# Both blocks' sums first at each boundary, a selection by blocks, and moved buffers in a two-layer trunk kernel

## The edit

At boundaries 0 and 2 VectorE and GpSimd take the order post 0, post 1, norm 0, norm 1, as at boundary 1; ScalarE's squares keep their order there. The first dense slab is cast and subtracted ahead of boundary 0, and the first expert slab is cast ahead of boundary 2; the latter's subtraction goes behind the selection. The dense stage's WH and WL buffers are turned by one. The last unit's activations go to parts of HTH and HTL. GpSimd's memsets of layer 1 wait for the second norm (`xn_done`), not for its root. `high_mix(0)` goes behind the copies of the heads. Router, selection and the transposes ahead of them work block by block, in other banks. The counts of filler matmuls differ.

```diff
...
-        boundary = [[(post, i + (not post), b) for post, b in
-                     (((True, 0), (True, 1), (False, 0), (False, 1)) if i == 1 else
-                      ((True, 0), (False, 0), (True, 1), (False, 1)))] for i in range(3)]
-        norm_order = [(False, 0, 0), (False, 0, 1)] + sum(boundary, []) + [(True, 3, 0), (True, 3, 1)]
+        both = [(True, 0), (True, 1), (False, 0), (False, 1)]
+        turns = [(True, 0), (False, 0), (True, 1), (False, 1)]
+        square_order = [(False, 0, 0), (False, 0, 1)]
+        norm_order = [(False, 0, 0), (False, 0, 1)]
+        for i in range(3):
+            square_order += [(post, i + (not post), b) for post, b in (both if i == 1 else turns)]
+            norm_order += [(post, i + (not post), b) for post, b in both]
+        norm_order += [(True, 3, 0), (True, 3, 1)]
...
-            return 2 * norm_order.index((post, i, b)) + h + 1
+            if i == 3 and post:
+                return 2 * len(square_order) + 2 * h + b + 1
+            return 2 * square_order.index((post, i, b)) + h + 1
...
+        def down_in(u):
+            return (HTH[:, 0:2, :], HTL[:, 0:2, :]) if u == DENSE_UNITS - 1 else (DAH, DAL)
+        def block_of(n):
+            return bank[n][:, :].rearrange("p (k t) -> p k t", k=4)
         def ht_before(i):
...
                     if b:
-                        if i == 2:
-                            for _ in range(halves):
-                                zero_bank(5, T)
-                        else:
-                            fill(halves)
+                        fill(halves)
                     pe.wait_ge(xn_done, TB * i + b + 1)
...
-                for _ in range(15 if l else 8):
+                for _ in range(11 if l else 8):
                     zero_bank(0, T)
-                norm_transpose(2 * l, 4 * l)
+                norm_transpose(2 * l)
...
             def dense():
-                fill(2)
-                norm_transpose(1, 12)
+                fill(10)
+                norm_transpose(1)
                 fill(2)
...
                     pe.wait_ge(slabs_used, BASE_DENSE + m + 1)
-                    hi, lo = WH[:, m % NSPLIT, :], WL[:, m % NSPLIT, :]
+                    hi, lo = WH[:, (m + 1) % NSPLIT, :], WL[:, (m + 1) % NSPLIT, :]
                     if kind == "d":
                         pe.wait_ge(dal_d, u + 1)
+                        dah, dal = down_in(u)
                         wh = hi.rearrange("p (j n) -> p j n", j=2)
...
                             for j in range(2):
-                                for n, (x_, w_) in enumerate(((DAH, wh), (DAH, wl), (DAL, wh))):
+                                for n, (x_, w_) in enumerate(((dah, wh), (dah, wl), (dal, wh))):
                                     for c in range(2):
...
                     for k in range(KT):
-                        if b == 0:
-                            ht_ready(3, k)
-                            if k == 0:
-                                ht_ready(3, 1)
-                        t = nc.tensor.matmul(bank[0][:, b * NE:(b + 1) * NE], HT[:, k, b * P:(b + 1) * P], rt[:, k, :],
+                        pe.wait_ge(ht_a if k >= 4 else ht_v, 4 * ht_before(3) + b + 1)
+                        t = nc.tensor.matmul(bank[6 + b][:, 0:NE], HT[:, k, b * P:(b + 1) * P], rt[:, k, :],
                                              start=k == 0, stop=k == KT - 1)
-                t.then_inc(lg_ps, 1)
-                fill(5)
-                pe.wait_ge(sel_done, 1)
+                    t.then_inc(lg_ps, 1)
+                for _ in range(3):
+                    zero_bank(5, T)
+                pe.wait_ge(sel_done, TB)
                 dst = bank[3]
...
             def experts():
-                fill(4)
-                norm_transpose(3, 13)
+                fill(11)
+                for b in range(TB):
+                    pe.wait_ge(xn_done, TB * 3 + b + 1)
+                    for k in range(KT):
+                        at = (k % 4) * P
+                        t = nc.tensor.transpose(bank[2 * b + k // 4][:, at:at + P], XN[:, b, k * P:(k + 1) * P], ident)
+                        if k % 4 == 3:
+                            t.then_inc(ht_tr, 1)
                 routing()
...
                 load_gain(i)
-                for post, _, b in boundary[i]:
+                for post, b in both if i == 1 else turns:
                     if post:
...
                         square_x(i + 1, b)
-                        if b == 0 and meanwhile:
-                            meanwhile()
+                if meanwhile:
+                    meanwhile()
...
+                if i == 3:
+                    for b in range(TB):
+                        act.wait_ge(ht_tr, 4 * i + 2 * b + 2)
+                        nc.scalar.copy(HT[:, 4:8, b * P:(b + 1) * P], block_of(2 * b + 1)).then_inc(ht_a, 1)
+                    return
                 gain = par(i // 2, "g_ffn" if i % 2 else "g_mix")
...
                     act.wait_ge(ht_tr, 4 * i + k // 2 + 1)
-                    if i == 3:
-                        nc.scalar.copy(HT[:, k, :], bank[k // 2][:, (k % 2) * T:(k % 2 + 1) * T]).then_inc(ht_a, 1)
-                        continue
                     nc.scalar.activation(HT[:, k, :], bank[k // 2][:, (k % 2) * T:(k % 2 + 1) * T], ACT.Identity,
...
                     act.wait_ge(dm_used, m - NSPLIT + 1)
-                nc.scalar.copy(WH[:, m % NSPLIT, :], RING[:, (BASE_DENSE + m) % NSLOT, :]).then_inc(dh_done, 1)
+                nc.scalar.copy(WH[:, (m + 1) % NSPLIT, :], RING[:, (BASE_DENSE + m) % NSLOT, :]).then_inc(dh_done, 1)
...
                 t.then_inc(sg_done, 1)
-                high_mix(0)
                 copy_head(4)
...
                 copy_head(7)
+                high_mix(0)
                 squares_out(0)
...
                     act.dma_start(GF, g_pre[:, :]).then_inc(gf_in, 16)
-                between(2 * l, None if l else lambda: high(0))
+                if l:
+                    high_part(0, 1)
+                else:
+                    high(0)
+                between(2 * l, None if l else lambda: high(1))
...
-                high(1)
                 gain = par(0, "g_ffn")
...
                 load_gain(3)
-                for n in range(1, NSPLIT + 1):
+                for n in range(2, NSPLIT + 1):
                     high_part(0, n)
...
                     v = STAT[:, 4 + b:5 + b]
-                    pool.wait_ge(sq_done, half_squares(post, i, b, 1) + (i == 3 and post and b == 0))
+                    pool.wait_ge(sq_done, half_squares(post, i, b, 1))
                     nc.gpsimd.tensor_scalar(v, STAT[:, 2 * b:2 * b + 1], STAT[:, 2 * b + 1:2 * b + 2], EPS, ALU.add, ALU.add)\
...
-            def mixer(l):
-                if l == 0:
-                    rstd(norm_order[0:2])
-                rstd(boundary[2 * l])
             def ones_rows(l):
...
             ones_rows(0)
-            mixer(0)
-            rstd(boundary[1])
-            pool.wait_ge(rstd_done, norm_count(False, 2, 1))
+            rstd(norm_order[0:10])
+            pool.wait_ge(xn_done, TB * 2 + 2)
             ones_rows(1)
-            mixer(1)
+            rstd(norm_order[10:14])
             pool.wait_ge(xg_zero, 16 * NE)
...
+                if i == 3:
+                    for b in range(TB):
+                        dve.wait_ge(ht_tr, 4 * i + 2 * b + 1)
+                        nc.vector.tensor_copy(HT[:, 0:4, b * P:(b + 1) * P], block_of(2 * b)).then_inc(ht_v, 1)
+                    return
                 gain = par(i // 2, "g_ffn" if i % 2 else "g_mix")
...
                     dve.wait_ge(ht_tr, 4 * i + k // 2 + 1)
-                    if i == 3:
-                        nc.vector.tensor_copy(HT[:, k, :], bank[k // 2][:, (k % 2) * T:(k % 2 + 1) * T]).then_inc(ht_v, 1)
-                        continue
                     TS(HT[:, k, :], bank[k // 2][:, (k % 2) * T:(k % 2 + 1) * T], gain[:, k:k + 1], None, ALU.mult)\
...
-            def between(i, meanwhile=None):
-                for post, _, b in boundary[i]:
+            def between(i):
+                for post, b in both:
                     if post:
                         gain_out(i, b)
-                        if b and meanwhile:
-                            meanwhile(0)
                         add_out(i, b, TMP)
-                        if b and meanwhile:
-                            meanwhile(1)
                     else:
...
                     dve.wait_ge(dh_done, m + 1)
-                    TT(WL[:, m % NSPLIT, :], RING[:, (BASE_DENSE + m) % NSLOT, :], WH[:, m % NSPLIT, :].bitcast(F32),
-                       ALU.subtract).then_inc(slabs_used, 1)
+                    TT(WL[:, (m + 1) % NSPLIT, :], RING[:, (BASE_DENSE + m) % NSLOT, :],
+                       WH[:, (m + 1) % NSPLIT, :].bitcast(F32), ALU.subtract).then_inc(slabs_used, 1)
...
                     dve.wait_ge(prod_d, u + 1)
-                    if u:
+                    if 0 < u < DENSE_UNITS - 1:
```

(36 more changed lines are left out.)

## The computation

```python
for i in range(DEPTH):                       # two layers, 256 tokens of width 1024, float32
    h = rmsnorm(x, norm_mix_pre[i])
    proj = h @ w_in[i]
    # forgetting attention (8 heads), causal pooling (4 windows), diagonal complex scan (16 groups)
    mixed = concatenate([rmsnorm(attn, ...), rmsnorm(pool, ...), rmsnorm(ssm, ...)])
    x = x + rmsnorm(mixed @ w_out[i], norm_mix_post[i])
    h = rmsnorm(x, norm_ffn_pre[i])
    if i % 2 == 0:
        f = (silu(h @ wg) * (h @ wu)) @ wd                       # FFN_DIM 2816
    else:
        top_v, top_i = top_k(h @ router, 2); gates = softmax(top_v)
        f = sum over 8 experts of gate_e * swiglu(h, wg[e], wu[e], wd[e])   # EXPERT_DIM 3584
    x = x + rmsnorm(f, norm_ffn_post[i])
```

## Where the time went without the edit

| | |
|---|---|
| time, median of 3 runs | 1441.02 us (1439.16 to 1441.35) |
| the profiled execution's own time | 1440.14 us |
| its span | 1438.3 us |
| busy: PE, DVE, ACT, POOL | 98%, 86%, 61%, 3% |
| granted clock of PE | 0.994 |
| a dense or trunk slab, issue to landing, median of 57 | 4.9 us |
| subtraction of an expert slab on DVE (L1876), mean of 335 | 2.289 us |
| cast of an expert slab on ACT (L1269), mean of 336 | 1.909 us |

### Profiler output for the unedited kernel

How to read it: one execution, slowest core, us unless ns; L and a number is a source line. 1 busy time by engine, 2 the same in 40 slices (tenths; PEclk the granted TensorE clock), 3 DMA queues, 4 the chain that set the end, 5 groups by cost and what they waited for, 6 DMA issues and landing times.

```text
span 1438.3 us, 17524 instructions
## 1 busy us (share of the span) xinstructions
PE 1410.7 (98%) x7044; PEld 1175.4 (82%) x7044; DVE 1233.2 (86%) x1273; ACT 884.1 (61%) x805; POOL 43.6 (3%) x51
## 2 busy tenths in 40 slices
PE   8999999999999999999999999999999999999997
PEld 6878999987878788888888888888888888888875
DVE  7986576645885999999999999999999999999997
ACT  4264444323264677777777777777777777777764
POOL 1001000002000200000000000000000000002000
PEclk9999999999999999999999999999999999999999
DMA  9506645541206799999999999999999999999991
GB/s 379 184 29 261 222 177 191 190 161 59 89 1 278 312 418 367 377 400 364 377 401 365 373 387 380 362 385 397 354 377 408 362 379 398 388 364 384 421 365 72
DMA packets 70679, 437.16 MB, mean 304 GB/s; under 512 B 7312, under 2 KB 15536, under 8 KB 20160
## 3 DMA queue, kind: packets, MB, share of 16 engines
q1 hardware_dynamic: 67616, 425.42, 76.6%
q10 hardware_dynamic: 1824, 6.36, 1.1%
q0 software_dynamic: 1152, 4.19, 0.7%
HBM read 424.90 MB, written 11.04 MB: 303 GB/s over the span
## 4 chain that ended last, share of the span: by engine, by line
PE 65%; issue 30%; POOL 2%; DVE 1%; DMA 1%; ACT 1%; SPq 0%; POOLq 0%; DVEq 0%; ACTq 0%
PE bank L915 37%; PE bank L889 18%; PE bank L561 2%; PE bank L948 1%; PE bank L568 1%; POOL RSTD L1363 1%; POOL STAT L1356 1%; PE bank L878 0%; DMA y_scratch<-YE 0%; DMA X<-x 0%; PE bank L846 0%; PE bank L713 0%; POOL YB L1398 0%; DVE WL L1876 0%; PE bank L528 0%
## 5 line engine op out<-in xcount | busy, mean ns | idle before, releaser
L1876 DVE TENSOR_TENSOR WL<-RING,WH 128x2048 fp32r<-128x2048 f32 x335 | 765.7, 2289 | 54.4 <-ACT WH L1269 44.3
L1269 ACT CAST WH<-RING 128x2048 fp32r<-128x2048 f32 x336 | 641.2, 1909 | 255.0 <-PE bank L915 192.2
L915 PE MATMUL bank<-WH,XGH 128*128 128x512 f32 x896 | 360.4, 402 | 0.8 <-DVE WL L1876 0.8
L915 PE MATMUL bank<-WH,XGL 128*128 128x512 f32 x896 | 350.8, 392 | 0.0
L915 PE MATMUL bank<-WL,XGH 128*128 128x512 f32 x896 | 349.2, 390 | 0.0
L915 PEld LDWEIGHTS bank<-WH,XGL 128*128 128x128 f32 x896 | 168.1, 188 | 37.3
L915 PEld LDWEIGHTS bank<-WH,XGH 128*128 128x128 f32 x896 | 168.2, 188 | 32.9 <-DVE WL L1876 1.4
L915 PEld LDWEIGHTS bank<-WL,XGH 128*128 128x128 f32 x896 | 168.7, 188 | 32.2
L889 PE MATMUL bank<-WH,ATH 128*128 128x512 f32 x448 | 138.6, 390 | 0.1
L889 PE MATMUL bank<-WL,ATH 128*128 128x512 f32 x448 | 138.3, 389 | 0.0
L889 PE MATMUL bank<-WH,ATL 128*128 128x512 f32 x448 | 138.2, 389 | 0.0
(11 more groups left out here) (275 smaller groups left out, 1431.1 us busy)
## 6 DMA issues: line engine op xcount, KB each, us to landing
RING<-w_moe SPq DMA_DIRECT2D x336, 1024.0 KB, 6.9
RING<-w_trunk SPq DMA_DIRECT2D x57, 1024.0 KB, 4.9
xg_scratch<-CST SPq DMA_DIRECT2D x8, 512.0 KB, 6.5
XT<-xg_scratch SPq DMA_DIRECT2D x7, 512.0 KB, 7.7
y_scratch<-YE ACTq DMA_DIRECT2D x7, 512.0 KB, 7.5
GB<-g_post ACTq DMA_DIRECT2D x4, 512.0 KB, 4.7
PAR<-params SPq DMA_DIRECT2D x1, 1920.0 KB, 13.9
CST<-consts SPq DMA_DIRECT2D x1, 1032.0 KB, 15.7
```

Source lines behind the costliest of these rows:

```text
L915: t = nc.tensor.matmul(bank[u % 2][0:SLOTS, :], x_[:, kt, :], w_[:, k, :], start=kt == 0 and o == 0, stop=kt == KT - 1 and o == 2)
L1269: nc.scalar.copy(WH[:, (n - 1) % NSPLIT, :], RING[:, (BASE_MOE + n - 1) % NSLOT, :]).then_inc(wh_done, 1)
L1876: TT(WL[:, (n - 1) % NSPLIT, :], RING[:, (BASE_MOE + n - 1) % NSLOT, :], WH[:, (n - 1) % NSPLIT, :].bitcast(F32), ALU.subtract).then_inc(s ...
```

## Forecast, written ahead of the run

From about 471 us the experts keep TensorE fed; ahead of them the longest chain through all engines sets the pace. Terms -2.2 -1.4 -1.55 +1.1 +0.9 -0.5 sum to -3.7 us: 1437.3 us, range 1434.3 to 1440.3.

## Measured

The kernel needs nearly the same time, 0.31% more.

The change made the kernel slower: 1444.79 us (median of 10 runs, 1443.78 to 1447.55) against 1440.9 us before (median of 10, 1439.16 to 1441.92). The ratio is 1.0031, with a 95% interval of 1.0022 to 1.0040. The forecast was 1437.3 us, and the time lies above its range of 1434.3 to 1440.3.

What follows compares the result with a forecast made beforehand.

Steps and rivals of the forecast that it cites:

- +0.9 for the cast of the first expert slab: Layer 1: the cast of the slab, landed near 440 us, takes back about 0.9 us of the mixer's gain.
- -0.5 for the selection by blocks: Last boundary: one-hot from 467.22 to about 464.5 us, but VectorE's added subtraction leaves the third slab's only 0.5 us gained.
- sentence on the other side: Slabs' casts land later, fewer fillers lower the clock, both boundaries lose 3 us each: 1444 us; slower by over 0.2%: 0.06.
- The sums were to come 1.4 us earlier: Last boundary: the sums come 1.4 us earlier, ahead of the selection by blocks.
- The early terms: Stages ahead of the last boundary: mixers -2.2, dense activations -1.4, norm beside the memset -1.55, first boundary +1.1 us.
- Mixers, forecast -2.2 us: Both mixers: TensorE's 1.85 us wait for the turned heads' copies shrinks as a cast comes later, 1.1 us a layer.
- First boundary, forecast +1.1 us: First dense slab's cast and subtraction stand ahead; block 0 begins 3.4 us late, the second norm 1.1 us late.
- Last dense activations, forecast -1.4 us: End of the dense stage: TensorE's 1.4 us wait for the last activations goes with another buffer.
- Norm beside the memset, forecast -1.55 us: Layer 1: VectorE's second norm, 2.30 us beside GpSimd's memset, takes 0.75 us once the memset waits: 1.55 us gained.

## Afterwards

### Why the prediction was wrong

The time went the other way than forecast, 1444.79 us against 1437.3. The main cause lies at the last boundary and the start of the experts, for which the forecast had +0.4 us in all: +0.9 for the cast of the first expert slab, which now stands ahead of the boundary, and -0.5 for the selection by blocks and what follows on VectorE. With the last boundary and all behind it put back alone the kernel took 1438.81 us, 5.98 us less. Two things hold 5.15 of these 5.98 us: TensorE's clock fell for want of filler matmuls (2.96 us when mended alone), and VectorE's gate weights stood in front of a slab (3.24 us alone). The other 2 us of the miss are early gains that did not come.

**The first cause: filler matmuls were taken away, and TensorE's clock fell.** The change's counts of filler matmuls leave TensorE idle at the last boundary, 2.3 and 1.1 us ahead of the two blocks' transposes. The granted clock was then 0.50 from about 453 to 470 us, some 17 us, where the kernel before had 0.50 for 6.6 us. With filler put back at the last boundary alone the kernel took 1441.83 us, 2.96 us less. At the first two boundaries the same lack let the clock fall in some executions; filler there brought 2.55 us in a kernel that otherwise kept the change's early parts (1438.81 to 1436.26 us). How much of these 2.55 us the kernel after itself loses is not shown: its profiled execution had the clock fall at the first boundary only, and took 0.3 us more there than the kernel with filler. The forecast named a lower clock only in its sentence on the other side, at a price of 1444 us, and gave a slower kernel a chance of 0.06; it left the clock out of its sum and never held the fillers' length against the new waits. That 1444 lies near the measured time is in part luck. The sentence had the casts landing late and 3 us lost at each of two boundaries; the first dense slab's cast began at 118.38 us, earlier than its reading of 119.1, and the first boundary lost 0.9 us, the last one nearly 6. The trace before held a measure for the fillers: at boundary 1, which had this order of norms already, fifteen fillers (6.64 us) reached up to the first transposes, where the change has eleven (4.9 us at this clock).

The Trainium skill, page "TensorE: Matmul & The Clock Gate", section "Part 1: The HAM clock gate", puts it so: "the default state is throttled, and activity releases the throttle". By that rule the trace agrees: at the falls told here TensorE had idled (2.3 us, 1.9 us) or worked in narrow matmuls (the router's, 8 columns wide, before the fall at 458.7 us in the kernel before).

**The second cause: the gate weights stood in front of a slab.** The change moves VectorE's gate weights (2.1 us) from a wait, which was 2.50 us long in the kernel after, to the stretch between the gathered halves and the third expert slab. TensorE waited 1.89 us for that slab, and its clock fell again for about 3.4 us. With the gate weights back in front of the gathered half the kernel took 1441.55 us, 3.24 us less; with that and the filler at the last boundary, 1439.64 us, 5.15 us less. The forecast saw that this slab would wait on VectorE. The step that failed is its term of -0.5 us: the one-hot was to come 2.7 us earlier and the first slab's subtraction of 2.3 us to take back all but 0.5 of that. Counted from the mixer's last matmul, so that the early gains are left out, the third slab's subtraction began 5.7 us later than before (33.69 us against 27.98). Three things are read from the traces, the first two in part the same microseconds:

- The sums were to come 1.4 us earlier. But the load of the post norm's gain stood behind the cast of the first expert slab on ScalarE, VectorE's first product waited for it (6.47 us, to 440.59 us), and the last norm began 8.07 us behind the mixer's last matmul instead of 7.58, so 0.5 us later. How much of that is the load and how much the new order was not measured.
- The one-hot came 1.7 us later (22.30 us against 20.60), because the transposes, the router and the position matmuls ran at half clock. With the filler alone it came after 19.46 us, 1.1 us earlier than before.
- The gate weights came to lie wholly in the way, while VectorE waited 2.50 us for the slow gather just ahead of them; the forecast had added up VectorE's work and left out this wait. With them put back the subtraction began 2.15 us earlier.

**The early terms.** They summed to -4.05 us. In the profiled executions the lead at the second mixer's end is 3.0 us in the kernel after and 3.3 us in the one with full filler and the old last boundary (443.28 against 446.62 us); that kernel's medians are 1436.26 us against 1441.08, 4.8 us less, its profiled execution 1436.84 us against 1440.14, 3.3 less. Stage by stage:

- Mixers, forecast -2.2 us for a cast moved behind the head copies: this term came to about half, and by another way. In the second mixer the gain is nothing, 110.57 us from its first matmul to the filler behind its last, against 110.56: the wait of 1.85 us became one of 1.17 and one of 0.64 for ScalarE's squares. In the first mixer the stage ended 1.2 us sooner (from one and the same matmul to the filler behind the last, 74.58 to 124.51 us against 74.01 to 125.16), since TensorE's clock no longer fell behind the wait (0.50 in the window of 98 to 100 us before, 1.00 after; the sums over the squares took 1.13 us instead of 1.91). The step that failed took the heads' wait as the last on its chain, when the squares come from VectorE and ScalarE work that the change leaves where it was.
- First boundary, forecast +1.1 us: from the mixer's last matmul to the first dense one it took 11.97 us against 11.11, and 11.69 with filler. So +0.9, of which 0.3 is the clock. The slab's cast and subtraction ahead of the sums did delay block 0 (first product at 122.53 us instead of 119.88).
- Last dense activations, forecast -1.4 us: the dense stage took 186.97 us against 188.65, so -1.7.
- Norm beside the memset, forecast -1.55 us: the second boundary took 9.58 us against 11.14, so -1.56. The Trainium skill's page "SBUF — State Buffer", section "SBUF: two separate sides", calls the ports that VectorE and GpSimd share an exclusive lock and not a split of bandwidth. The trace agrees roughly: the norm took 2.30 us beside a memset of 1.80 us, and 0.75 us without it.

Step by step, from the kernel before: the kernel with full filler and the old last boundary took 4.8 us less, the early fillers taken away gave +2.55, the new last boundary +5.98; the sum is +3.7 us, and +3.9 was measured. The steps share their medians, so that they add up is no proof of its own; the gap of 0.2 is the kernel before's median (1441.08 against 1440.9 us). Of the 5.98, the gate weights and the filler hold 5.15. The remaining 0.8 us was not split by a run. In the kernel with both put back, the last norm still began 8.13 us behind the mixer's last matmul instead of 7.58, and VectorE still waited 0.43 us for a gather that took 5.08 us at half clock instead of 3.84. These two are the likely parts, which is argued and not shown.

### What to carry to other kernels

A filler count is part of the schedule: when norms or sums are put in another order, lay the fillers' length against each new wait of TensorE, and read the granted clock in windows of 2 us around it, not the mean of the kernel (0.994 against 0.990 here). When work is moved ahead on an engine, look at the loads that the same engine issues behind it: the gain's load came behind a cast that waited 6.26 us for its slab. A small piece of work on a nearly full engine belongs in that engine's waits: moving 2.1 us from a wait to a place ahead of a slab cost 3.2 us. When a wait is taken away, ask first which other wait ends next behind it: in the second mixer 1.85 us turned into 1.17 and 0.64.

### What was not expected of the hardware

- A wait costs twice: 1.89 us of idle TensorE up to 479.6 us were followed by about 3.4 us at 0.50, in which matmuls of 128x512 began every 0.43 us instead of every 0.23. Taking a cause of 2.1 us away gave back 3.24.
- The fall at the early boundaries differs between executions of almost the same code. The second mixer's first matmuls began at 333.03 us in the profiled execution of the kernel after, and at 334.44 and 334.69 us in those with filler added later in the program, with the clock at 0.50 there. The Trainium skill's page "TensorE: Matmul & The Clock Gate", section "Part 1: The HAM clock gate", notes that the count of slow matmuls varies from run to run.
- The fillers did not bring the clock back at once: in the kernel after, six filler matmuls over 2.91 us at 461.45 us ended at 0.50, and 1.00 came only at about 470 us, well into the gather that began at 467.14.
